# First norm's scale and shift loaded by column groups and summed on TensorE, with the first projections added up by pairs of feature tiles

**Profile.** The page is one execution under the profiler, slowest core; times in us unless marked ns, Lnnn a source line. Parts: engine busy times, 40 slices in busy tenths (PEclk is TensorE's granted clock), DMA queues, the critical chain, the costliest instruction groups (busy, mean ns, idle before and its releaser), DMA issues.

```text
span 1463.3 us, 18686 instructions
## 1 busy us (share of the span) xinstructions
PE 1406.7 (96%) x7447; PEld 1187.9 (81%) x7447; DVE 833.2 (57%) x1300; ACT 655.4 (45%) x1202; POOL 704.5 (48%) x377
## 2 busy tenths in 40 slices
PE   7789989999999999999999999999999999999997
PEld 7668778988888888887877877888898888888886
DVE  5567746677878675646777975644366311213125
ACT  4455536434332332634777764456454332323232
POOL 1246554455554553653333453348806655646440
PEclk7899999999999999999999999999999999999998
DMA  9525532365556464321222221114301232232311
GB/s 328 132 65 163 178 108 99 111 205 183 181 186 221 164 200 153 112 83 58 58 58 71 74 58 58 58 58 152 108 30 58 90 112 86 98 104 87 115 58 58
DMA packets 141767, 167.62 MB, mean 115 GB/s; under 512 B 14192, under 2 KB 125424, under 8 KB 141680
## 3 DMA queue, kind: packets, MB, share of 16 engines
q1 hardware_dynamic: 141680, 166.42, 35.7%
HBM read 164.31 MB, written 2.10 MB: 114 GB/s over the span
## 4 chain that ended last, share of the span: by engine, by line
PE 83%; DVE 8%; ACT 4%; POOL 2%; issue 1%; DMA 1%; SPq 0%; DVEq 0%; ACTq 0%
PE B L550 80%; PE B L972 1%; POOL WL L2241 1%; ACT WH L1156 1%; DVE SC L1899 1%; PE B L782 1%; DVE SC L2127 1%; DVE ZF L2102 1%; PE B L665 1%; DMA RAW<-in_x 1%; POOL G L2279 0%; DVE M L2100 0%; DVE ZF L2082 0%; DVE SC L1716 0%; PE B L688 0%
## 5 line engine op out<-in xcount | busy, mean ns | idle before, releaser
L2241 POOL TENSOR_TENSOR WL<-RAW,WH 128x512 fp32r<-128x512 f32 (+1 forms) x196 | 476.9, 2447 | 520.3 <-ACT WH L1156 475.0
L550 PE MATMUL B<-HH,WH 128*128 128x512 f32 (+2 forms) x1040 | 404.1, 391 | 6.0 <-ACT HH L1242 2.1
L550 PE MATMUL B<-HH,WL 128*128 128x512 f32 (+2 forms) x1040 | 397.1, 384 | 0.0
L550 PE MATMUL B<-HL,WH 128*128 128x512 f32 (+2 forms) x1040 | 385.6, 383 | 0.0
L550 PE MATMUL B<-ZR,WH 128*128 128x512 f32 (+1 forms) x1200 | 326.0, 359 | 0.1
L1156 ACT ACTIVATE WH<-RAW 128x512 fp32r<-128x512 f32 (+1 forms) x196 | 195.3, 1026 | 193.7 <-PE B L550 185.6
L550 PEld LDWEIGHTS B<-ZR,WH 128*128 128x128 f32 x1200 | 214.4, 189 | 33.4 <-POOL WL L2241 0.3
L550 PEld LDWEIGHTS B<-HH,WH 128*128 128x128 f32 x1040 | 196.7, 189 | 46.1 <-issue 4.3
L550 PEld LDWEIGHTS B<-HH,WL 128*128 128x128 f32 x1040 | 196.4, 189 | 39.0
L550 PEld LDWEIGHTS B<-HL,WH 128*128 128x128 f32 x1040 | 191.8, 189 | 34.3
L550 PE MATMUL B<-ZR,WL 128*128 128x512 f32 (+1 forms) x600 | 214.8, 358 | 0.0
(11 more groups left out here) (230 smaller groups left out, 1647.9 us busy)
## 6 DMA issues: line engine op xcount, KB each, us to landing
ZF<-in_w_ada SPq DMA_DIRECT2D x84, 512.0 KB, 4.5
RAW<-in_w_ff SPq DMA_DIRECT2D x32, 1024.0 KB, 5.3
RAW<-in_w_up SPq DMA_DIRECT2D x22, 1024.0 KB, 5.1
RAW<-in_w_in SPq DMA_DIRECT2D x16, 1024.0 KB, 5.0
RAW<-in_w_in SPq DMA_DIRECT2D x19, 512.0 KB, 5.1
RAW<-in_w_down SPq DMA_DIRECT2D x8, 1024.0 KB, 5.5
G<-in_w_ada SPq DMA_DIRECT2D x8, 512.0 KB, 10.2
RAW<-in_w_out SPq DMA_DIRECT2D x4, 1024.0 KB, 5.0
```

The lines of the kernel that those rows point to most:

```text
L550: return e.matmul(out, l, r, start=start, stop=stop)
L2241: e.tensor_tensor(lo[:, at], k.RAW[:, i % 2, at], hi[:, at].bitcast(F32), ALU.subtract).then_inc(*w.hit((i, q)))
```

**Timings so far.**

| what | before |
|---|---|
| three runs, us | 1469.25, 1467.45, 1463.28 (median 1467.45) |
| the profiled execution's time; its span | 1463.28 us; 1463.3 us |
| TensorE matmul busy | 1406.7 us (96%) |
| VectorE, GpSimd, ScalarE busy | 833.2, 704.5, 655.4 us |
| chain that ended last, by engine | PE 83%, DVE 8%, ACT 4%, POOL 2% |
| first 512-column matmul starts | 46.52 us |
| DMA up to 56 us | 15.71 MB, mean 281 GB/s |

**Task.**

```python
c_act = jax.nn.silu(c)
mod = c_act @ w_ada[l] + b_ada[l]          # 1024 -> 6 * 1024
sh1, sc1, g1, sh2, sc2, g2 = [m[:, None, :] for m in jnp.split(mod, N_MOD, axis=-1)]

h = rmsnorm(x, norm1_g[l]) * (1.0 + sc1) + sh1
proj = h @ w_in[l]                         # q (512), k (128), v (128), u_pool (512)
...
q = apply_axial_rope(rmsnorm(q, q_norm_g[l]), tables)
k = apply_axial_rope(rmsnorm(k, k_norm_g[l]), tables)
att = blocked_gqa(q, k, v)
pool = pool_mixer(u_pool, w_pool[l], pool_scale[l])
mix = jnp.concatenate([att, pool], axis=-1) @ w_out[l]
x = x + g1 * mix
...                                        # norm, gated feed-forward, second block
```

**Change tried.** Scale and shift are loaded in four groups of 256 columns and all 1,024 rows (`pair(g)`), alternating between two buffers, and TensorE alone sums them, 32 one-column products a group. As each group is there, VectorE forms two feature tiles, ScalarE rounds them, VectorE takes the low part, and TensorE adds these two tiles to q0, k, q1 and v (`rows_of`), whose four accumulators stay open. The first four weight slabs are loaded between the groups and split by quarters; x arrives in another buffer, so the first slab waits for nothing. q2, q3 and p0 now all come ahead of the attention loop, and p1 to p3 five steps sooner in it.

```diff
-T1 = {"q3": 0, "p0": 5, "p1": 10, "p2": 15, "p3": 20}
-POOL_OUT = {24: 0, 26: 1, 28: 2, 30: 3}
-SPLIT1 = {t + q: q for t in (0, 8, 14, 28) for q in range(4)}
+T1 = {"p0": -4, "p1": 5, "p2": 10, "p3": 15}
+POOL_OUT = {20: 0, 22: 1, 24: 2, 26: 3}
+SPLIT1 = {t + q: q for t in (0, 14, 28) for q in range(4)}
...
-        self.xtok = self.RAW[:, :, :].rearrange("p a (b n) -> p (a b) n", b=2)
+        self.xtok = G[:, :].rearrange("p (b n) -> p b n", b=4)
...
+        self.away = {"q23": (ZR[:, 8192:12288], None, None),
...
+    def pair(self, g, j):
+        at = 2048 * (j == 0)
+        return (self.ZF, self.G)[g % 2][:, at:at + 2048].rearrange("p (k n) -> p k n", k=8)
...
 # TensorE
+    def rows_of(name, keys, lo, hi):
+        bs = [B.take(pe, "main", key) if lo == 0 else B[key] for key in keys]
         for i, b in enumerate(bs):
+            for j in range(lo, hi):
+                wh, wl = slab(name, j)
+                pe.wait_ge(hh[0, j])
                 mm(b[:, :], wh[:, j, 128 * i:128 * i + 128], HH[:, j, :], j == 0, False)
                 mm(b[:, :], wl[:, j, 128 * i:128 * i + 128], HH[:, j, :], False, False)
         for i, b in enumerate(bs):
+            for j in range(lo, hi):
+                wh, _ = slab(name, j)
+                pe.wait_ge(hl[0, j])
                 t = mm(b[:, :], wh[:, j, 128 * i:128 * i + 128], HL[:, j, :], False, j == 7)
...
+    def ada_pair(g, j):
+        b = B.take(pe, "ada", ("pair", g)) if j == 1 else B["pair", g]
+        pe.wait_ge(k.sig(f"in_pair{g % 2}{j}")[g])
+        pe.wait_ge(a_x["ca"])
+        for f in range(2):
+            for kt in range(8):
+                t = mm(b[:, 2 * j + f:2 * j + f + 1], k.pair(g, j)[:, kt, 128 * f:128 * f + 128], k.CA[:, kt:kt + 1],
+                       j == 1 and f == kt == 0, j == 0 and f == 1 and kt == 7)
...
-    for j in (1, 0):
-        for n in range(8 - 8 * j, 8 - 8 * j + SHARED):
-            ada_chunk(n)
-        ada_sum(j)
+    first = (("q0k", ("q0", "k")), ("q1v", ("q1", "v")))
+    ada_pair(0, 1)
+    ada_pair(0, 0)
+    rows_of(*first[0], 0, 2)
+    ada_pair(1, 1)
+    ada_pair(1, 0)
+    ada_pair(2, 1)
+    rows_of(*first[0], 2, 4)
+    rows_of(*first[1], 0, 2)
+    ada_pair(2, 0)
+    rows_of(*first[1], 2, 4)
+    rows_of(*first[0], 4, 6)
+    ada_pair(3, 1)
+    ada_pair(3, 0)
+    rows_of(*first[1], 4, 6)
+    rows_of(*first[0], 6, 8)
+    rows_of(*first[1], 6, 8)
...
+    proj("q2", "q23", 0, hx, 0, 2)
+    head("q0", "hd")
+    proj("q2", "q23", 0, hx, 2, 4)
+    head("k", "hd")
+    proj("q2", "q23", 0, hx, 4, 7)
+    head_rows("q0", "hd")
...
+    proj("q3", "q23", 128, hx, 6)
+    spend("q23", "q3")
+    proj("p0", "p01", 0, hx, ring="p")
...
 # ScalarE
+    def rounded(*js):
+        for j in js:
+            act.wait_ge(v_h["prod", j])
+            e.activation(k.HH[:, j, :], k.slot(j), ACT.Copy).then_inc(*hh.hit((0, j)))
+
+    quarters(0, 1)
+    rounded(0, 1)
+    quarters(1, 4)
+    quarters(0, 1)
+    rounded(2, 3)
+    quarters(1, 4)
+    rounded(4, 5)
+    quarters()
...
+    rounded(6, 7)
...
 # VectorE
+    def first_rows(g):
+        j = slice(2 * g, 2 * g + 2)
+        dve.wait_ge(ada_full["pair", g])
+        e.tensor_tensor(k.MOD[:, 0:2, j], B["pair", g][:, 0:4].rearrange("p (j f) -> p j f", j=2),
+                        k.vec(16, 16).rearrange("p (j f) -> p j f", j=2)[:, :, j], ALU.add).then_inc(*ada.hit(("pair", g)))
...
+        e.scalar_tensor_tensor(out=k.GS[:, 0, j], in0=k.MOD[:, 1, j], scalar=1.0, in1=k.vec(64)[:, j],
+                               op0=ALU.add, op1=ALU.mult).then_inc(*ada.hit(("gain", 0, g)))
+        for j in (2 * g, 2 * g + 1):
...
+            e.tensor_scalar(k.slot(j), k.slot(j), k.GS[:, 0, j:j + 1], k.MOD[:, 0, j:j + 1], ALU.mult, ALU.add).then_inc(
+                *hl.hit(("prod", j)))
+        for j in (2 * g, 2 * g + 1):
+            dve.wait_ge(a_h[0, j])
+            e.tensor_tensor(k.HL[:, j, :], k.slot(j), k.HH[:, j, :].bitcast(F32), ALU.subtract).then_inc(*hl.hit((0, j)))
...
 # GpSimd
-    weights()
-    weights()
-    weights()
+    for _ in range(4):
+        quarters()
     sine("q0", QKS["q0"][0])
...
 # SyncE
+    def pair(g):
+        if g == 1:
+            sp.wait_ge(k.sig("pe_x")[7])
+            sp.wait_ge(k.sig("act_sq")[0, 3])
+        if g > 1:
+            sp.wait_ge(ada_full["pair", g - 2])
+        for j in (1, 0):
+            load(f"in_pair{g % 2}{j}", g, k.pair(g, j),
+                 a["w_ada"][0, :, 1024 * j + 256 * g:1024 * j + 256 * g + 256].rearrange("(k p) n -> p k n", p=128))
...
-    for n in range(10):
-        ada(n)
+    pair(0)
     weights()
-    for n in range(10, EARLY):
-        ada(n)
+    pair(1)
+    weights()
+    pair(2)
+    weights()
+    pair(3)
+    load("in_cst", 0, k.CST[:, 128:576], a["consts"][:, 128:576])
     weights()
```

**Forecast.** TensorE was taken to bound the kernel except ahead of the first projection. 17, 22, 13 and 14.5 us reach 67 us, about 19 more the loop's start at 86; net about 9 us less gives 1458 us, range 1446 to 1471.

**Outcome.** New time over old: 1.0192, so slower.

The kernel after takes 1495.53 us (median of 4 runs, 1493.65 to 1498.14), the kernel before 1468.03 us beside it (1463.28 to 1469.25): ratio 1.0192, 95% interval 1.0178 to 1.0205. It is slower by 27.5 us, where 1458 us was forecast.

The account below looks back on a forecast made before the run.

Parts of the forecast that it names:

- the price of the products: Ahead of the loop: 128 one-column products on TensorE take 22 us, between 0.11 and 0.21 us each.
- The end of q0, k, q1 and v: Ahead of the loop: x and transposes, products and 96 matmuls put the end of these four projections near 67 us.
- from the loop goes this work: Attention loop: q3 and p0 (10.5 us), already done ahead of it, leave the loop; net about 9 us less.
- the loop begin 3 us later: Loop start: q2, q3 and p0 with the heads, about 19 us, put it at 86 us, against 83 before.
- some idle time late in it: Late in the loop: some of 5.8 us idle in 180 to 200 us goes, as pooling starts five steps sooner.
- half clock early and full clock late: Ahead of the loop: TensorE's clock is low for most of the early pieces and full in the second half.
- the 96 matmuls of q0, k, q1 and v: Ahead of the loop: 30 matmuls at 0.42 us (13 us) and 66 at 0.22 us (14.5 us).
- The named way to the other side: Ahead of the loop: half clock until first projections end, loop start near 104 us, about 1478 us; slower by over 0.5%: 0.14.
- The overlap by pairs: Ahead of the loop: projections start by pairs of feature tiles, 96 matmuls spread among TensorE's 128 one-column products.
- VectorE's sums did leave the path: Ahead of the first projection, whose first 512-column matmul started at 46.52 us: the change removes VectorE's running sums.
- The loads did not bind: Up to the last pair: about 13 MB, some 45 us at 306 GB/s, hold TensorE back only early.

**Why the prediction was wrong.**

The main cause of the slowdown is that the sums of scale and shift, shared before by VectorE and TensorE, are all on TensorE, as float32 products of one column, which take that engine's time ahead of everything else. The trace records such a product as two passes. In the kernel before, TensorE ran 96 passes and VectorE added up the other ten chunks meanwhile; in the kernel after it runs 256 passes for 44.3 us. With nothing changed but this share (the kernel before with all 16 chunks on TensorE) the time was 1490.59 us against 1467.55 for the kernel before beside it, 23 us of the 27.5 us. With half the products left out of the kernel after it was 1471.1 us, 24.4 us less.

**The step that failed: the price of the products.** The prediction read from the trace that 32 one-column products take 6.83 us, and put 128 of them at 22 us. The row's x32 counts passes, and 24 chunk products of the code are x48 in the trace: 32 passes are 16 products. So the term is double, 44.3 us measured; this is 22 of the 37.5 us by which the forecast of 1458 us missed. The end of q0, k, q1 and v, put at 67 us, came at 91.4 us. The count in the code (two column blocks by eight row tiles, twice a group) beside the row's count would have shown it.

**A second step failed: "from the loop goes this work".** The prediction had the loop begin 3 us later and the time fall by 9 us, since q3 and p0 (10.5 us) are done ahead of the loop and some idle time late in it goes; so the loop and what follows had to become some 12 us shorter. The loop took 105.8 us instead of 105.1. From the first to the fifth maximum q3 had filled waits, and without it this stretch grew from 27.8 to 29.9 us, at a clock of 0.77 instead of 1.00; the rest of the loop gave back 1.4 us. The run with half the products left out sets this step apart from the first: its passes took 16.4 us, less than the 22 us of the forecast, and it still needed 1471.1 us, 13 us above the forecast. Its loop began 8.4 us later than in the kernel before (it has two waits ahead of it, 4.58 and 3.10 us) and took 104.2 us, so hardly anything of the 12 us came. Why the early loop does not get shorter is read from the trace; no run isolates it. The run that put q3 and p0 back into the loop took 1504.72 us, but it packed q3 into two steps instead of four and its loop grew to 115.5 us, so it does not show the price of the move. In it TensorE stood 9.9 us before the first score, until the chain of the head norms was through, a time that the two projections fill in the kernel after.

**The clock was right on average, not in its course.** The prediction had half clock early and full clock late. The granted clock went up and down with each stretch: 0.50 in 20 to 30 us, 0.50 in 40 to 50, 0.83 in 60 to 70, 0.72 in 70 to 80. The mean came out close all the same: 0.173 us a pass, where 22 us for 128 are 0.17, and 28.6 us from start to start for the 96 matmuls of q0, k, q1 and v, where 27.5 were forecast. With another course behind it, this closeness is partly luck. At full clock alone 256 passes would be 256 x 0.113 = 29 us, an estimate from the 3.63 us of 32 passes, so some 15 us of the 44.3 are the clock's. The named way to the other side, half clock until the projections are done, was put at 1478 us with the same halved count, and so was too low too.

**The overlap by pairs bought nothing.** The products and the projections run on one engine, so a pair of tiles that starts early only moves work around in its queue. With column groups and pairs kept and what follows put back as before, the loop's first maximum started at 104.73 us; with sums on TensorE but neither groups nor pairs, at 103.09 us. The alternation moved the low clock as well: in the kernel after the 256 passes took some 44 us instead of 50 in one piece, and the 96 matmuls 28.6 us instead of 24.5.

**What held.** VectorE's sums did leave the path, and the first 512-column matmul did start at 30.47 us instead of 46.52. The loads did not bind: only when half the products were left out did TensorE wait for them ahead of the loop, 4.58 us in one place. (13 MB at 306 GB/s are 42 us and not some 45; nothing hung on it.)

What stays open are the other 5 us between 1490.59 us (sums on TensorE alone) and 1495.53 us (all of the change): the intervals of the two ratios (1.0128 to 1.0181 and 1.0178 to 1.0205) just touch, and the runs do not split this rest. The profiled executions point at the moved projections: the loop's first maximum comes at 113.04 us instead of 103.09, about what 48 matmuls at 0.22 us take, and the loop is not shorter for it (105.8 and 106.3 us).

**What to carry to other kernels.**

Count the passes of a small product in the trace against the products in the code before pricing it, and price it for the engine that will be the bottleneck afterwards. In these kernels VectorE added up a chunk of 128 x 1,024 in 1.3 us beside TensorE, and TensorE needs 16 passes for the same chunk: 1.8 us at full and 3.5 us at half clock, worked out from 0.113 and 0.217 us a pass. Here work that was pipelined against other work of the same engine was not hidden, and work taken out of a stretch with waits did not shorten it.

**What the runs showed of the hardware.**

- A float32 product with one moving column cost as much as a projection matmul of 512 columns: in the kernel after two passes of 0.113 us at full clock against 0.23 us from start to start (58.12 to 58.35 us), and two of 0.217 us against 0.43 us at half clock (54.88 to 55.31 us). Each pass had a 128 x 128 weight load of its own: in the kernel before 48 loads of 7.74 us in all stand beside 48 passes of 7.72 us.
- The Trainium skill, page "FP8 and Floating Point Precision", section "TensorE Precision Notes", gives true FP32 as four passes through the array. The trace records two to a product (x64 for 32 products), and the sum goes by these.
- TensorE's clock fell although the engine had no gap: in the kernel before with all sums on TensorE, one-column passes ran back to back from 16.80 to 66.87 us, and the granted clock was 1.00 in 10 to 20 us, 0.57 in 20 to 30 and 0.50, the 1.2 GHz level, from there to 60 us. After 512-column matmuls it came back; in the kernel after such matmuls start 0.43 us apart from 53.03 us on, and 0.23 us apart from 57.89 us on, which is the 2.4 GHz level.
- The Trainium skill, page "TensorE: Matmul & The Clock Gate", section "Why this matters for your kernels", advises to leave no idle gaps between bursts so that the clock does not drop. The trace shows a case beside it: the stretch of one-column passes had no gap, and the clock dropped as well.
